# When a weight tile is rounded, and where the pieces of another weight matrix are split: a two-layer trunk on one core

## The edit

Three places in the plan move. Rounding and refining tile 7 (`("settle", 0, 3)`, the fourth tile in order) goes from the middle of use 5 to its head, ahead of tile 3's sigmoids and scan. The pieces of the output weights are split in uses 5, 6, 8 and 9 in place of 0, 1, 5 and 6, and their loads and stores, and the store of the previous head's gated output, move in the DMA queue's program: the first two loads come behind tile 4's transfers, none between those of tile 7 and of tile 3. The gate weights are split in use 6 in place of 5. In use 7 the settle of tile 3 comes ahead of the read of tile 0.

```diff
-                        5: [("scores", 0, 5)],
+                        5: [("settle", 0, 3), ("scores", 0, 5)],
...
-                     5: [("read", 0, 4), ("settle", 0, 3)],
+                     5: [("read", 0, 4)],
                      6: [("read", 0, 5)],
-                     7: [("read", 0, 6), ("settle", 0, 5)],
+                     7: [("settle", 0, 5), ("read", 0, 6)],
...
-    SPLIT_AT = [0, 1, 5, 6]
-    SPLITS_AFTER = {1: ("store", 0), 2: ("store", 1), 3: ("load", 2), 4: ("load", 3), 5: ("store", 2), 6: ("store", 3)}
+    SPLIT_AT = [5, 6, 8, 9]
     TURN_AT = 5
-    STORE_AT = 4
+    STORE_AT = 5
...
             def carry_all(h, b):
 
                 group = h - 1
+                split = 0 <= group < 4
+                if group >= 1:
+                    store_half(sp, m_in, w_out, link, group - 1, 3)
                 for k in range(TILES):
                     carry(h, k)
+                    if k == 0 and group >= 1:
+                        for i in range(2):
+                            sp.wait_ge(link["w_parts_stored"][i], group * 64)
+                    if k == 0 and split:
+                        for i in range(2):
+                            load_raw_half(sp, m_in, w_out, link, group, i)
                     if k == STORE_AT and h >= 1:
                         store(h - 1, 1 - b)
-                    if 0 <= group < 4 and k in SPLITS_AFTER:
-                        what, part = SPLITS_AFTER[k]
-                        if what == "load":
-                            load_raw_half(sp, m_in, w_out, link, group, part)
-                        else:
-                            store_half(sp, m_in, w_out, link, group, part)
-                if 0 <= group < 4:
-                    for i in range(2):
-                        sp.wait_ge(link["w_parts_stored"][i], group * 64 + 64)
-                if group + 1 < 4:
-                    for i in range(2):
-                        load_raw_half(sp, m_in, w_out, link, group + 1, i)
+                    if k == 5 and split:
+                        store_half(sp, m_in, w_out, link, group, 0)
+                    if k == 6 and split:
+                        store_half(sp, m_in, w_out, link, group, 1)
+                        load_raw_half(sp, m_in, w_out, link, group, 2)
+                    if k == 7 and split:
+                        load_raw_half(sp, m_in, w_out, link, group, 3)
+                        store_half(sp, m_in, w_out, link, group, 2)
...
-                    if projects and i == (5 if plan is PLAIN else 3):
+                    if projects and i == (6 if plan is PLAIN else 3):
                         split_hi(n, 3)
...
-                    if projects and i == (5 if plan is PLAIN else 3):
+                    if projects and i == (6 if plan is PLAIN else 3):
                         split_lo(n, 3)
...
+                for i in range(USES):
+                    if i < NAT:
+                        scale_keys(h, b, i)
                     if splits_rows(h) and i in SPLIT_AT:
                         split_half_lo(pool, m_in, link, h - 1, SPLIT_AT.index(i))
```

More of the change, by code:

```diff
@@ L1119, in _, with scale_keys @@
             rms_of_x(1)
+            def scale_keys(h, b, i):
+                n, nb = h + 1, 1 - b
+                if known_first(n) and i + 2 < TILES:
+                    rms_of_x(i + 2)
+                if known_first(n) and i == NAT - 1:
+                    pool.wait_ge(pool_made, 7)
+                    pool.tensor_copy(diagonal[:, SEQ - P:SEQ], c["ident"][:, :]).then_inc(pool_made, 1)
+                rms = inv_rms[nb][i]
+                pool.wait_ge(sums_ready, 2 * (NAT * n + i) + 2)
+                if i >= 2 or not known_first(n):
+                    pool.wait_ge(rms_ready, NAT * n + i - 1)
+                pool.tensor_tensor(mean_sq[i % 2][:, :], sum_sq[i % 2][:, :], c["head_eps"][:, 0:2],
+                                   ALU.add).then_inc(mean_ready, 1)
+                pool.wait_ge(mean_ready, NAT * n + i + 1)
+                if not (isinstance(n, int) and n < 2):
+                    pool.wait_ge(sigmoids_ready, UNITS * (n - 1))
+                pool.tensor_tensor(rms[:, 0:2], mean_sq[i % 2][:, :], c["minus_half"][:, 0:2],
+                                   ALU.pow).then_inc(k_ready, 1)
+                pool.wait_ge(k_ready, 2 * (NAT * n + i) + 1)
+                pool.tensor_tensor(rms[:, 2:3], rms[:, 0:1], c["minus_one"][:, :], ALU.mult).then_inc(rms_ready, 1)
+                pool.wait_ge(raw_ready, NAT * n + i + 1)
+                if i >= 4 or not known_first(n):
+                    pool.wait_ge(qk_turned, PAIRS * n + (i - 4) // 2 + 1)
+                pool.tensor_tensor(raw[i % 4][:, 1, :], raw[i % 4][:, 1, :], rms[:, 1:2].to_broadcast([P, P]),
+                                   ALU.mult).then_inc(k_ready, 1)
@@ L1121, in step @@
             def step(h, b, plan, projects):
-                n, nb = h + 1, 1 - b
                 if not projects:
                     return
[L1125 to L1149, removed]
```

## What the kernel has to compute

```python
def stick_breaking_layer(h, norm_gain, w_in, q_gain, k_gain, w_out):
    u = rms_norm(h, norm_gain)
    proj = u @ w_in
    q, k, v, gate = jnp.split(proj, 4, axis=-1)
    q = rms_norm(split_heads(q, SB_HEADS), q_gain)
    k = rms_norm(split_heads(k, SB_HEADS), k_gain)
    v = split_heads(v, SB_HEADS)
    o = merge_heads(stick_breaking_attention(q, k, v))
    return (o * jax.nn.silu(gate)) @ w_out

# in stick_breaking_attention, for each block of 128 queries, z = q k^T / sqrt(128):
        log_beta = jax.nn.log_sigmoid(z)
        log_skip_j = jnp.where(causal, jax.nn.log_sigmoid(-z), 0.0)
        log_skip = lax.cumsum(log_skip_j, axis=3, reverse=True) - log_skip_j
        weights = jnp.where(causal, jnp.exp(log_beta + log_skip), 0.0)
        outs.append(jnp.einsum('bhts,bhsd->bhtd', weights.astype(vb.dtype), vb))
```

## Baseline

| | before |
|---|---|
| median of three runs | 1165.6 us (1163.66 to 1167.12) |
| the profiled execution | 1166.37 us, span 1164.7 us |
| TensorE matmuls busy | 1145.4 us, 98% |
| VectorE busy | 830.9 us, 71% |
| ScalarE busy | 417.7 us, 36% |
| GpSimd busy | 185.9 us, 16% |
| granted TensorE clock, mean | 0.999 |

### Its profile

One profiled execution on the slowest core, in us unless ns is written; L12 is line 12 of the kernel. 1 busy time (PEld: TensorE's weight loads), 2 busy tenths in 40 slices (PEclk: granted clock), 3 DMA queues, 4 the chain that ended last, 5 costly groups with the idle time before them and its releaser, 6 DMA issues. The chain is left out here.

```text
span 1164.7 us, 19853 instructions
## 1 busy us (share of the span) xinstructions
PE 1145.4 (98%) x7012; PEld 1050.1 (90%) x7012; DVE 830.9 (71%) x1620; ACT 417.7 (36%) x887; POOL 185.9 (16%) x360
## 2 busy tenths in 40 slices
PE   8999999999999999999999999999999999999998
PEld 8999998999898999988888989999999999999787
DVE  5768787859686876674343887888888888788421
ACT  5544545444444445452223232323232322222200
POOL 2412342414243222010004000000000000000000
PEclk9999999999999999999999999999999999999999
DMA  8233455554654431166523111324242321118441
GB/s 253 56 120 111 145 176 156 190 147 163 188 167 141 138 100 46 48 257 197 176 91 91 37 37 52 103 65 136 81 128 85 116 91 37 46 37 303 145 140 73
DMA packets 145214, 141.78 MB, mean 122 GB/s; under 512 B 19936, under 2 KB 117472, under 8 KB 145120
## 3 DMA queue, kind: packets, MB, share of 16 engines
q1 hardware_dynamic: 106336, 120.88, 32.0%
q10 hardware_dynamic: 38784, 19.67, 6.3%
HBM read 93.86 MB, written 46.66 MB: 121 GB/s over the span
## 5 line engine op out<-in xcount | busy, mean ns | idle before, releaser
L28 PE MATMUL p_proj<-w_qkv_hi,ut_hi 128*128 128x384 f32 x504 | 173.4, 344 | 0.4 <-DVE ut_lo L926 0.4
L30 PE MATMUL p_proj<-w_qkv_hi,ut_lo 128*128 128x384 f32 x504 | 169.8, 337 | 0.0
L29 PE MATMUL p_proj<-w_qkv_lo,ut_hi 128*128 128x384 f32 x504 | 169.5, 336 | 0.0
L28 PE MATMUL p_proj<-w_ig_hi,next_hi 128*128 128x256 f32 x512 | 145.5, 284 | 0.0
L29 PE MATMUL p_proj<-w_ig_lo,next_hi 128*128 128x256 f32 x512 | 143.1, 279 | 0.0
L30 PE MATMUL p_proj<-w_ig_hi,next_lo 128*128 128x256 f32 x512 | 143.0, 279 | 0.0
L938 DVE TENSOR_TENSOR_SCAN a_skip<-a_skip,a_diagonal 128x641 f32<-128x641 f32 (+3 forms) x64 | 90.2, 1410 | 38.5 <-ACT a_beta L757 38.5
L28 PE MATMUL p_proj<-next_hi,w_qf_hi 128*128 128x512 f32 x282 | 113.2, 402 | 0.0
L30 PE MATMUL p_proj<-next_hi,w_qf_lo 128*128 128x512 f32 x282 | 110.1, 390 | 0.0
L29 PE MATMUL p_proj<-next_lo,w_qf_hi 128*128 128x512 f32 x282 | 109.9, 390 | 0.0
L28 PEld LDWEIGHTS p_proj<-w_qkv_hi,ut_hi 128*128 128x128 f32 x504 | 95.3, 189 | 1.4 <-issue 0.7
(11 more groups left out here) (259 smaller groups left out, 2826.6 us busy)
## 6 DMA issues: line engine op xcount, KB each, us to landing
stage<-in_hg_w_in_dram SPq DMA_DIRECT2D x32, 512.0 KB, 4.3
stage<-in_sb_w_in_dram ACTq DMA_DIRECT2D x24, 512.0 KB, 5.5
w_out_hi_scratch<-m_in SPq DMA_DIRECT2D x32, 256.0 KB, 2.3
w_out_lo_scratch<-m_in SPq DMA_DIRECT2D x32, 256.0 KB, 2.6
m_in<-mixed_scratch SPq DMA_DIRECT2D x12, 448.0 KB, 5.8
a_gated<-in_x_dram SPq DMA_DIRECT2D x8, 512.0 KB, 4.6
m_in<-in_sb_w_out_dram SPq DMA_DIRECT2D x16, 256.0 KB, 4.2
ut_hi<-w_out_hi_scratch SPq DMA_DIRECT2D x8, 512.0 KB, 8.6
```

Of the source, the lines that this page charges most:

```text
L28: pe.matmul(out, w_hi, m_hi, start=start, stop=False, skip_group_check=True)
L29: pe.matmul(out, w_hi, m_lo, start=False, stop=False, skip_group_check=True)
L30: return pe.matmul(out, w_lo, m_hi, start=False, stop=stop, skip_group_check=True)
```

## Forecast, written ahead of the run

TensorE, busy 98% of the span, was taken to bound the kernel. 6 to 9 us removed less 1 to 3 for new waits, some 5.5 us: 1165.6 - 5.5 = 1160.1 us, range 1157.0 to 1164.8.

## Timing with the edit

The edit hardly moved the run time (+0.20%).

The changed kernel takes 1167.53 us (median of 13 runs, 1165.82 to 1170.6), the kernel before 1165.51 us beside it. The ratio is 1.0020 with a 95% interval of 1.0012 to 1.0029: a small loss of about 2 us, clear of the noise.

What follows compares the result with a forecast made beforehand.

Steps and rivals of the forecast that it cites:

- What bounds the kernel: TensorE bounds the kernel where the change acts, busy 98% of the span; only its waits can be won.
- the ceiling: In the attention heads, the change can win only what TensorE waits for, about 20 us idle in all.
- the two rows of waits that the forecast used: TensorE's waits: seven for the settled weights' low part, 7.1 us, and one of 2.0 us for ScalarE's sigmoids.
- Tile 7 settled earlier, and its product no longer late: Use 5: rounding can start at 221.5 to 222.5, subtraction ends by about 225, product could start at 226.1, not 227.75.
- Most of the 7.1 us should go: Weights-times-v product: about a microsecond of slack remains, so most of seven waits for the low part, 7.1 us, goes.
- VectorE returns it by having no subtraction at 226.48: Tile 3's sigmoids and scan come 1.1 to 1.3 us later; VectorE returns this, having no tile 7 subtraction at 226.48.
- 1 to 3 us back for new waits: Waits the change opens, with pieces in uses 8 and 9 and raw loads meeting tile 5's transfers: 1 to 3 us.
- Loads off tile 7's transfers help it to land: Raw loads leaving uses 3 and 4, and first stores leaving uses 1 and 2, help tile 7's transfers; no separate size.
- The 2.0 us wait for ScalarE's sigmoids: One score product waits 2.0 us for ScalarE's sigmoids; moving raw loads and first stores perhaps helps it.
- The way to the other side: Tile 7's reads land after 223, later products wait over 1 us in six heads: 1170 us; slower by over 0.3%: 0.09.

Runs made afterwards that it cites:

- the first experiments: Four kernels that undo or do one part of the change, 11 or 12 runs each, beside one kernel before: 1166.58, 1167.32, 1167.33 and 1164.04 us against 1166.48.

## Afterwards

### Why the prediction was wrong

Forecast were 1160.1 us and a gain of 5.5 us (range 1157.0 to 1164.8); measured were 1167.53 us and a loss of 2 us, ratio 1.0020 (1.0012 to 1.0029).

The main cause: settling tile 7 at the head of use 5 moves TensorE's waits to the next product instead of removing them, since ScalarE stands idle for tile 7's transfer there, ahead of tile 3's sigmoids, and tile 3 then comes late. With only the plan's settles moved on the kernel before, the waits for settled weights were 7.4 us where they had been 7.1, and the ratio 1.0006 (0.9994 to 1.0017). With the pieces already moved, adding the settles took the ratio from 0.9987 (0.9978 to 0.9995) to 1.0007 (0.9998 to 1.0017). Splitting the gate weights in use 6 then turns no change into a loss: alone 1.0014 (1.0004 to 1.0024), and 1.0007 to 1.0020 on top of the rest, where the intervals overlap. Moving the pieces is the one part that helps, 0.9987.

The trace of the kernel before had the answer. In its head around 300 us tile 3's low part is ready at 303.76 (the subtraction starts at 303.08 and takes 0.68), and its product starts at 303.81:

```profile
303.08 0.68 DVE L988 TENSOR_TENSOR a_wt_lo<-a_beta,a_wt_hi 128x512 fp32r<-128x512 f32 x1
```

```profile
303.81 0.39 PE L28 MATMUL a_p_o<-a_wt_hi,a_v_hi 128*128 128x256 f32 x1
```

The slack, the time for which the data lay ready, is 0.05 us, and it is 0.05 or 0.06 us in four of the six heads, in two of which TensorE already waits a little (1.8 and 1.9 us in the first and the last head). So whatever TensorE gains at the product before, it waits for here, unless tile 3 comes sooner too. Moving the pieces makes it come sooner: with them alone the slack in those four heads is 0.55 to 0.84 us.

Taken in the order pieces, settles, gate, the steps are -0.13, +0.20 and +0.13% of the time; they end at the +0.20 measured because each is counted from the one before. Another order gives other sizes: on the kernel before, the settles cost 0.06% and the gate 0.14%. TensorE's waits show 0.9 us of the loss of 2 us (10.0 us against 9.1); the rest is open.

Point by point:

- **What bounds the kernel: right; the ceiling: too high.** TensorE is 98% busy before and after, and the gain was sought in its waits. But the "about 20 us idle" are those of the whole span (19.3); between 60 and 540 us, where the change acts, TensorE idles 10.0 us before, 9.1 of them in the two rows of waits that the forecast used.
- **Tile 7 settled earlier, and its product no longer late: right.** It was forecast that the rounding could start as soon as the reads have landed and that the subtraction ends ahead of TensorE. In the kernel after, tile 7 is rounded 3.0 us behind tile 6 instead of 5.6 in the head that the forecast read, 3.0 to 3.9 instead of 4.4 to 7.0 over the six heads, and in no head does TensorE wait at the products of tiles 6 and 7.
- **"Most of the 7.1 us should go": the step that failed.** Of these waits 5.8 us stayed. The forecast took a wait for removed because its own releaser came sooner, and did not ask what TensorE meets next. That is the product of tiles 2 and 3, with 0.05 us of slack in the trace of the kernel before: what TensorE gained at tiles 6 and 7 it waited for there.
- **"VectorE returns it by having no subtraction at 226.48": wrong for what counts.** The delay of tile 3 was sized at 1.1 to 1.3 us, close to the rounding (1.06) and the subtraction (1.21) alone, and taken for harmless; ScalarE's idle time at the settle, 1.7 to 2.5 us in the kernel after, was left out. Between two kernels that differ in the settles only, tile 3's sigmoids came 1.6 us later in the head that the forecast read (2.0 us in the mean of six heads), its scan 1.7 us, and the copy of use 6, which stands in ScalarE's program behind the read of tile 3, 2.6 us. VectorE does the same work in the end, but tile 3's transfer and all behind it start late. Between 60 and 540 us, VectorE's idle time for the rounded weights is 34.4 us in the kernel after; it was 19.2 in the kernel before.
- **1 to 3 us back for new waits: too small.** At tiles 2 and 3 alone TensorE waits 5.8 us in the kernel after, 0.9 in the kernel before; with 1.3 us for the gated product and 1.0 for the gate's low part that is 7.2 us more, against 6.2 us saved at tiles 6 and 7. The places named for these waits, pieces in uses 8 and 9 and raw loads beside tile 5's transfers, were not the ones: with the pieces moved alone the kernel gained, though tile 5's write took 3.0 us to land in place of 2.5.
- **The gate split was not costed at all.** Its 1.05 us on ScalarE and 1.24 us on VectorE moved from use 5 to use 6, between the copy of use 6 and the settle of tile 2, hence onto the chain with the 0.05 us of slack. Moved alone it raised the waits for settled weights from 7.1 to 9.6 us.
- **Loads off tile 7's transfers help it to land: hardly; help at another place.** A 128 KB read of tile 7 lands in 2.9 to 3.7 us with and without them, and with the early settle tile 7's rounding came only 0.25 us sooner behind tile 6's once they were moved (mean of six heads). With the pieces alone it is tile 3's write that gained, 4.3 to 2.0 us, and tile 2's, 4.5 to 3.6. In the kernel after the early settle uses that up, since it sends tile 3 off later.
- **The 2.0 us wait for ScalarE's sigmoids: unchanged** (1.9 us).
- **The way to the other side** was named: ScalarE stands at the settle before tile 3's sigmoids, and later products wait in every head. Its condition, that tile 7 lands late, was not needed: an idle time of 1.7 to 2.5 us at the settle was enough. The 1170 us given for it were too many.

That it is the place ahead of tile 3's sigmoids and scan that costs, and not an earlier settle as such, is shown by two kernels that differ in this alone, both with the pieces moved, the gate split in use 5 and use 7 as before. With tile 7 settled ahead of them the waits for settled weights were 5.0 us, all at tiles 2 and 3, and the ratio 0.9999 (0.9990 to 1.0008). With it right behind them they were 2.9 us, 0.3 of it at tiles 2 and 3, and the kernel took 1161.8 us beside 1164.54 for the kernel before, ratio 0.9973 (0.9964 to 0.9982), about half of the gain that was forecast for the change.

### What to carry to other kernels

Before counting a wait as gain, find the next place at which the bounding engine takes something from the same chain, and read how long the data had been ready there. That slack is a first bound on what the earlier wait can give; part of the chain may move forward with the bounding engine, as in one head here, where 0.9 us were won over a slack of 0.56. On an engine that runs in order, a step that waits for a transfer belongs behind the work that others need, at the first place where the transfer has landed: of two kernels that differ only in this order one took 1161.8 us and the other 1163.9. Split a mixed change into its parts: here the pieces helped, the settles and the gate split took more back, and the sum hid it.

### What was not expected of the hardware

Some of TensorE's waits cost more than themselves. In the kernel before, TensorE waits 1.95 us until 267.83, and its granted clock then falls. The view by stretches (columns: stretch, length, TensorE busy with its count, granted clock, DMA share, GB/s):

```profile
265.00:270.00 5.00, 3.05 (x13) 0.87 0.42 142
270.00:275.00 5.00, 5.00 (x26) 0.79 0.48 164
```

This is 5 x 0.13 + 5 x 0.21 = 1.7 us of work lost. The same view of the kernel after:

```profile
270.00:275.00 5.00, 4.79 (x17) 0.66 0.28 81
305.00:310.00 5.00, 3.40 (x17) 0.83 0.88 247
310.00:315.00 5.00, 5.00 (x20) 0.83 0.40 124
```

They follow the waits of 1.93 us (until 270.21) and 1.66 us (until 306.60), and cost 1.7 us each (5 x 0.34, and 5 x 0.17 twice). A wait of 1.66 us until 240.12 was followed by none, and neither was the longest of the kernel before, 2.31 us until 355.62. The Trainium skill, "TensorE: Matmul & The Clock Gate", section "What's actually happening", says that the gate has two states, half and full clock, 1.2 and 2.4 GHz. The means of 0.66 to 0.87 over 5 us lie between these two levels, and the trace does not contradict it.

Over the runs, the mean of span x (1 - clock) is 2.0 us in the kernel after (13 runs) and 2.0 us in the kernel before (the 35 runs beside the first experiments), so these runs do not put the change's loss down to the clock; the clock is given to three digits, so one run's value is good to 0.6 us. Between other kernels it differs. It is 1.9 us with the pieces alone and 3.2 us with the settles added (11 runs each). And it is 0.3 us with tile 7 settled behind tile 3's sigmoids and scan, where no wait for weights is over 1.3 us (one wait of 2.1 us for sigmoids is left), against 1.9 us with it settled ahead of them, where two such waits are 2.0 and 2.2 us (11 runs each, on one chip). So the clock is part of what the hold of tile 3 costs. That the length of a wait decides this was not tested by itself.
